# A two-layer hybrid encoder step: expert rows fetched by indirect transfers from device memory, expert outputs kept slot by slot, residual and last norm token-major

## The diff under test

- **In.** After the second norm of layer 1, PE turns `hT` token-major (`turn_h`), ACT copies it to `h_tok`, and SP writes it to a device-memory tensor `h_rows`. For each pass DVE still makes `pick`, now in bfloat16; PE multiplies it by the tokens' numbers (`slot_tokens`, 10 matmuls of 2 columns), DVE turns that into 160 integers `idx`, and POOL issues two indirect transfers of 80 rows of 4 KB each (`gather`). PE turns the rows back feature-major (`turn_gathered`, 16 transposes), and ACT and DVE split them into `hg`. For the next pass POOL issues them after its fifth hidden block; PE turns them among the down blocks.
- **Out.** y of each pass is turned to slots as before, kept in `y_slots`, and written by POOL to `y_rows[pass]`, without gates. POOL waits for that write. Before, 15 transfers of zeros fill `y_rows` in layer 0.
- **Sum.** `pos` gives for each token the slots of its two choices. During the last pass POOL fetches the row of the choice that lies in an earlier pass for all tokens, and multiplies and adds it to `x_tok` (15 operations of 1024 columns among its hidden blocks); after the last pass it fetches the other choice's rows, and DVE adds them (`add_high`).
- **Gates and routing.** The multiplication by the gates on POOL, `rbc`, `pickT`, the scatter and the residual per pass go; the softmax of the two gates moves behind the first pass's fetch.
- **Residual and last norm.** `xT` is turned token-major (`turn_x`), and so is the layer's gate (`g2_row`); the norm's sums come from ACT's square with accumulation per token, and five transfers write y.
- **Weights.** The first expert's blocks 0 and 1 are fetched before the routing table is known (pass 0 always starts with expert 0), and split before the passes' table.

The diff, cut to its core:

```diff
@@ sync
-                    sp.wait_ge(table_ready, 1)
+                    ffn_fill(0, None, range(2))
+                    for t in range(TILES):
+                        sp.wait_ge(h_turned, 2 * (t + 1))
+                        sp.dma_start(scratch["h_rows"][tok(t), :], h_tok[0:ROWS[t], t, :]).then_inc(h_written, 16)
+                    sp.wait_ge(table_ready, 1)
...
-                        ffn_fill(it, expert)
+                        ffn_fill(it, expert, range(2, FB + KD))
+                        after = sp.value_load(etab[0:1, ds(it + 1, 1)], min_val=0, max_val=NEXP - 1)
+                        ffn_fill(it + 1, after, range(2))
@@ gpsimd
+                if L == 0:
+                    for n in range(MAX_PASS):
+                        pool.dma_start(scratch["y_rows"][n], t_in["c_zero"]).then_inc(y_cleared, 16)
...
+            def gather():
+                for c in range(2):
+                    G.indirect_dma_start(h_gathered[:, c, :], None, h_rows[:, :],
+                                         bass.IndirectOffsetOnAxis(ap=idx[:, c:c + 1], axis=0)).then_inc(h_full, 16)
+            pool.wait_ge(y_cleared, 16 * MAX_PASS)
+            pool.wait_ge(h_written, 16 * TILES)
+            pool.wait_ge(idx_evac, 1)
+            gather()
...
+            def expert_pass(it, add_low=None):
                 for f in range(FB):
-                    pool.wait_ge(sg_ready, it * FB + (2 * FB + f + 1))
-                    G.tensor_tensor(sge[f % 2], sge[f % 2], gcomp, ALU.mult).then_inc(e_gated, 1)
                     pool.wait_ge(hid_high, it * FB + (f + 1))
+                    if f == 4:
+                        pool.wait_ge(idx_evac, it + 2)
+                        pool.wait_ge(hg_turned, it * KD + KD)
                     G.tensor_tensor(hidE[:, f, 1, :], hide[f % 2], hidE[:, f, 0, :].bitcast(FP), ALU.subtract)\
                         .then_inc(hid_ready, 1)
+                    if f == 4:
+                        gather()
+                    if add_low and f >= 3:
+                        add_low(f - 3)
...
+                pool.wait_ge(y_kept, it * KD + KD)
+                out = pool.dma_start(y_rows[ds(it, 1)].rearrange("n c p d -> p (n c) d"), y_slots[:, :, :])
...
+                    pool.wait_ge(y_written, it * 16 + 16)
...
+            with pool.Fori(0, final) as it:
+                expert_pass(it)
+            pool.wait_ge(pos_ready, 1)
+            for t in range(TILES):
+                row_of_choice(0, t, low_rows[0:ROWS[t], t, :], low_full)
+            expert_pass(final, add_low)
+            for t in range(TILES):
+                row_of_choice(1, t, high_rows[t][0:ROWS[t], :], high_full[t])
@@ tensor
+                            if f == 2:
+                                slot_tokens(it + 1)
-                        gather(it + 1)
-                        pe.wait_ge(hid_ready, it * FB + 3 * FB)
...
-                        for d in range(KD + 2):
...
-                            if d >= 2:
-                                scatter(d - 2)
+                        for d in range(KD):
+                            if d >= 2:
+                                pe.wait_ge(yc_ready, it * KD + (d - 1))
+                            unit(4 + d % 2, FB + d, 0, FLO, lambda k: hidE[:, k], True, False, hid_there if d == 0 else None)
                             if d == 0:
+                                turn_gathered(it + 1, 0)
+                                turn_gathered(it + 1, 1)
+                            unit(4 + d % 2, FB + d, 1, FB - FLO, lambda k: hidE[:, FLO + k], False, True,
+                                 (lambda k: hid_there(FLO + k)) if d == 0 else None)
+                            if d:
+                                to_tokens(d - 1)
+                            if 1 <= d < KD - 2:
+                                turn_gathered(it + 1, d + 1)
+                        turn_gathered(it + 1, KD - 1)
+                        to_tokens(KD - 1)
@@ scalar
+                        def keep(d):
                             act.wait_ge(ytok_ready, it * KD + (d + 1))
+                            A(y_slots[:, :, d * P:(d + 1) * P], ps[0:CH, 6 + d % 2, 0:2 * P].rearrange("p (c n) -> p c n", c=2),
+                              ACT.Copy).then_inc(y_kept, 1)
@@ vector
+            def add_high(t):
+                r = ROWS[t]
+                dve.wait_ge(high_full[t], 16)
+                rows = high_rows[t][0:r, :]
+                ch.link(V.scalar_tensor_tensor(rows, rows, gate_f[0:r, 1, t:t + 1],
+                                               g2_row[0:r, t // SAMPLE, :], ALU.mult, ALU.mult))
+                dve.wait_ge(low_added, t + 1)
+                V.tensor_tensor(x_tok[0:r, t, :], x_tok[0:r, t, :], rows, ALU.add).then_inc(x_done, 1)
...
+            dve.wait_ge(fin_loaded, 16)
+            for t in range(3):
+                add_high(t)
+            roots(0)
+            scaled(0)
+            scaled(1)
+            for t in range(3, TILES):
+                add_high(t)
+            roots(1)
+            for t in range(2, TILES):
+                scaled(t)
```

More of the change, by code:

```diff
@@ new lines, in _, with slot_tokens @@
+                    for i in range(7, 2 * TILES):
+                        turn_h(i)
+                    def slot_tokens(n):
+                        pe.wait_ge(pick_ready, n + 1)
+                        for c in range(2):
+                            for t in range(TILES):
+                                last = mm(ps[0:CH, 7, 256 + 2 * c:258 + 2 * c], pick[:, t, c * CH:(c + 1) * CH], tokid[:, t, :],
+                                          start=(t == 0), stop=(t == TILES - 1))
+                        last.then_inc(idx_ready, 1)
@@ new lines, in _ @@
+                    pe.wait_ge(tokid_ready, 1)
+                    slot_tokens(0)
+                    for j in range(4, 2 * TILES):
+                        if j < 8:
+                            pe.wait_ge(h_turned, j + 3)
+                        else:
+                            pe.wait_ge(x_turned, j - 3)
+                        t, g = j % TILES, j // TILES
+                        turn(10 + j, lambda q: xT[:, 4 * g + q, tok(t)], ROWS[t], ident[:, :])
+                    for j in range(4):
+                        pe.wait_ge(x_turned, 7 + j)
+                        s, g = divmod(j, 2)
+                        for q in range(4):
+                            k = M_G2 + 4 * g + q
+                            last = mm(ps[:, 2 + j % 4, q * P:(q + 1) * P], mod[:, L, k, s:s + 1].to_broadcast([P, P]), ident[:, :],
+                                      start=True, stop=True)
+                        last.then_inc(turn_ready, 1)
@@ L1592, in _ @@
                         high(j, 1)
-            squares(2 * DEPTH, passes * KD + (xu(DEPTH - 1, "out") - KD))
-            root(2 * DEPTH)
+            A(sv[:, 1, :], sv[:, 0, :], ACT.Sqrt)
+            for a, b in TAIL:
+                for t in range(a, b):
+                    r = ROWS[t]
+                    act.wait_ge(x_done, t + 1)
+                    A(low_rows[0:r, t, :], x_tok[0:r, t, :], ACT.Square, accum_out=msq[0:r, t:t + 1]).then_inc(tok_squared, 1)
+                act.wait_ge(tail_v, b)
+                A(sv[:, 1, a:b], sv[:, 0, a:b], ACT.Sqrt).then_inc(tail_root, 1)
         @block.vector
@@ L2014, in _ @@
+                    V.tensor_copy(etab[:, MAX_PASS + 1:MAX_PASS + 2], cumm[:, NEXP - 1:NEXP]).then_inc(table_ready, 1)
                     dve.wait_ge(table_ready, 1)
+                    for j, w in ((1, 1), (0, 0), (0, 1)):
+                        low(0, j, w)
+                    ch.link(V.tensor_tensor(ex, lg, first, ALU.subtract))
+                    for k in range(KD):
+                        gathered_low(0, k)
+                    V.tensor_scalar(start_at, start_at, float(CAP), None, ALU.mult).then_inc(rexp_in, 1)
@@ new lines, in _ @@
+                    for c in range(2):
+                        ch.link(V.tensor_tensor(here, place_of, pos_f[:, c, :].unsqueeze(2).to_broadcast([P, TILES, NEXP]),
+                                                ALU.is_equal))
+                        ch.link(V.tensor_tensor(here, here, ga, ALU.mult))
+                        last = V.tensor_reduce(gate_f[:, c, :], here, AX.X, ALU.add)
+                        if c == 0:
+                            ch.link(last)
+                    last.then_inc(pos_ready, 1)
```

495 lines of the change are left out of this document (266 added, 229 removed).

## The computation

```python
def moe_ffn(h, router_w, router_b, wg, wu, wd):
    tok = h.reshape(-1, d)
    logits = (tok @ router_w).astype(jnp.float32) + router_b.astype(jnp.float32)
    top_val, top_idx = lax.top_k(logits, TOP_K_EXPERTS)
    wts = jax.nn.softmax(top_val, axis=-1)
    gate = jnp.sum(jax.nn.one_hot(top_idx, N_EXPERTS, dtype=jnp.float32) * wts[..., None], axis=1)
    out = jnp.zeros_like(tok)
    for e in range(N_EXPERTS):
        out = out + gate[:, e:e + 1].astype(tok.dtype) * swiglu(tok, wg[e], wu[e], wd[e])
    return out.reshape(bsz, t_new, d)
# in the layer:  x = x + g2 * f      after both layers:  rms_norm(x, final_norm_g)
```

## The kernel as it stood

| | |
|---|---|
| median of 3 runs | 2547.82 us (2547.38 to 2607.53) |
| the profiled execution | 2552.74 us, span 2550.9 us |
| PE, DVE, ACT, POOL busy | 94%, 56%, 36%, 19% of the span |
| transfers | 300 MB, mean 118 GB/s |
| first expert unit begins | 1764 us after the span's start |
| 8 passes, until the last unit's end | to 2520.6 us |

### Profiler output for the unedited kernel

One profiled execution on the slowest core, in us unless ns is written; L12 is line 12 of the kernel. 1 busy time (PEld: TensorE's weight loads), 2 busy tenths in 40 slices (PEclk: granted clock), 3 DMA queues, 4 the chain that ended last, 5 costly groups with the idle time before them and its releaser, 6 DMA issues.

```text
span 2550.9 us, 44323 instructions
## 1 busy us (share of the span) xinstructions
PE 2394.0 (94%) x17028; PEld 2235.9 (88%) x17028; DVE 1438.1 (56%) x2680; ACT 910.3 (36%) x1763; POOL 479.1 (19%) x334
## 2 busy tenths in 40 slices
PE   6998998999799999989899899988999999999996
PEld 3998996679799999989799766878999999999996
DVE  3687804534766566433292353443676676666666
ACT  2224312312321112232332132134665665665663
POOL 3333420003000000023334000211231231231230
PEclk8898998979899999989999896986999999999997
DMA  6343210012454454212222000203554554554552
GB/s 246 123 138 133 85 67 13 1 38 91 166 159 140 147 174 134 79 61 70 96 83 83 17 13 13 74 19 136 187 199 156 186 200 161 186 196 159 187 197 90
DMA packets 54165, 299.97 MB, mean 118 GB/s; under 512 B 6486, under 2 KB 6976, under 8 KB 34848
## 3 DMA queue, kind: packets, MB, share of 16 engines
q1 hardware_dynamic: 51616, 290.39, 33.0%
q0 software_dynamic: 2432, 7.94, 1.1%
HBM read 291.81 MB, written 6.49 MB: 117 GB/s over the span
## 4 chain that ended last, share of the span: by engine, by line
PE 54%; issue 36%; DVE 4%; POOL 3%; ACT 2%; DMA 2%; DVEq 0%; SPq 0%; POOLq 0%; ACTq 0%
PE ps L1169 22%; PE ps L859 9%; PE ps L798 6%; PE ps L1149 3%; PE ps L1208 3%; PE ps L736 2%; POOL slotsR L638 2%; PE ps L1019 2%; PE ps L1003 1%; PE ps L979 1%; DMA pp<-in_ada_w 1%; DVE gT L1677 1%; PE ps L1127 1%; PE ps L1153 1%; DMA slots<-in_gate_w 0%
## 5 line engine op out<-in xcount | busy, mean ns | idle before, releaser
L859 PE MATMUL ps<-hH,slotsR 128*128 128x272 f32 x1536 | 292.3, 289 | 3.9 <-ACT oT L1380 3.9
L638 POOL TENSOR_TENSOR slotsR<-slots,slotsR 128x1024 fp32r<-128x1024 f32 x64 | 157.0, 2475 | 668.2 <-ACT slotsR L1327 668.2
L1232 PE MATMUL ps<-hR,wR 128*128 128x272 f32 x2064 | 269.8, 295 | 7.5 <-DVE wR L2115 7.5
L1232 PEld LDWEIGHTS ps<-hR,wR 128*128 128x128 f32 x2064 | 268.8, 194 | 7.9 <-issue 7.9
L859 PEld LDWEIGHTS ps<-hH,slotsR 128*128 128x128 f32 x1536 | 244.6, 190 | 4.5 <-issue 4.5
L1169 PE MATMUL ps<-hg,wR 128*128 128x320 f32 (+1 forms) x1536 | 223.7, 307 | 4.9 <-DVE wR L2039 4.9
L1169 PEld LDWEIGHTS ps<-hg,wR 128*128 128x128 f32 x1536 | 220.3, 205 | 5.3 <-DVE wR L2039 5.3
L859 PE MATMUL ps<-hL,slotsR 128*128 128x272 f32 x768 | 224.1, 292 | 0.0
L638 POOL TENSOR_TENSOR slotsR<-slots,wz 128x1000 fp32r<-128x1000 f32 x36 | 92.1, 2582 | 676.7 <-ACT wz L1327 676.7
L798 PE MATMUL ps<-wz,hH 128*128 128x250 f32 (+1 forms) x720 | 207.3, 288 | 12.1 <-DVE hL L1630 6.7
L798 PE MATMUL ps<-slotsR,hH 128*128 128x250 f32 (+1 forms) x720 | 206.0, 286 | 0.0
(11 more groups left out here) (337 smaller groups left out, 5011.3 us busy)
## 6 DMA issues: line engine op xcount, KB each, us to landing
slots<-in_moe_gu_w SPq DMA_DIRECT2D x90, 1024.0 KB, 4.9
slots<-in_moe_down_w SPq DMA_DIRECT2D x64, 704.0 KB, 4.1
pp<-in_ada_w SPq DMA_DIRECT2D x80, 512.0 KB, 4.2
slots<-in_gate_w SPq DMA_DIRECT2D x24, 1024.0 KB, 4.9
slots<-in_ffn_gu_w SPq DMA_DIRECT2D x22, 1024.0 KB, 6.7
slots<-in_z_w SPq DMA_DIRECT2D x18, 1000.0 KB, 5.0
slots<-in_ffn_down_w SPq DMA_DIRECT2D x16, 704.0 KB, 5.7
slots<-in_out_w SPq DMA_DIRECT2D x8, 1024.0 KB, 4.8
```

Source lines behind the costliest of these rows:

```text
L638: G.tensor_tensor(low_part[:, c], raw[:, c], high[:, c].bitcast(FP), ALU.subtract).then_inc(pw_split, 1)
L859: last = mm(ps[:, 2 * out_pair + a, 0:HALF], w[:, c], r[:, n], start=(k == i == 0), stop=(k == KD - 1 and i == 2))
L1232: last = mm(ps[:, 2 * out_pair + h, 0:HALF], (w or wR[:, buf])[:, a, k * P:(k + 1) * P], rhs(k, b)[:, c], start=(first and k == 0 and i == ...
```

## Timing with the edit

The edit saved 6.2% of the run time.

The changed kernel takes **2389.48 us** (median of 4 runs, 2384.32 to 2398.86) against 2547.6 of the kernel before on the same chip: ratio 0.9375, 95% interval 0.9339 to 0.9412. The forecast was 2389. That the number was met to the microsecond is luck: errors of about 14 us each cancelled. Two of them are worth more than the number: the passes were better than forecast, and the last pass was 15 us worse, for a reason that a row of the trace before already pointed to.

A forecast was written before the change was run, and what follows sets the result against it. PE was taken to set the pace. First unit 1764.03 - 33, seven periods of 78.1, last pass 76.6 and 38 behind it gave a span of 2392.3; with 1.8 around it, less 4.9, 2389 us; range 2345 to 2440.

The forecast's parts named there:

- first unit: Before the passes: gates' rows and gather go, splits move ahead; start 33 us earlier, give or take 8, near 1731.
- seven periods: Inner passes: 78.1 us each, from 71.7 of PE work, 3.5 idle and 2.9 lost to the clock.
- last pass, to the last unit's end: Last pass: 71.7 of PE work, 2.9 of slow start and 2 of POOL running behind, 76.6 us.
- behind the last unit: After the last unit: y's write, fetch, DVE's sums, norm and output take 38 us, 7.7 more than before.
- PE's work: Each pass: gate/up units, down blocks, turns and slot products keep PE busy for 71.7 us.
- The pass's end: End of every pass: block 1's transfer chain leaves PE idle for 3.5 us (bounds 0 and 4.5); the slower clock costs 2.9.
- rival of no slow start: Pass's end: the gap closes or is too short for the clock to fall; total 2352 to 2366, chance 0.18.
- a longer idle stretch than before, so the same fall: Pass's end: 3.5 idle exceeds the earlier 1.27 and 1.62 together, so the clock falls to 0.50 again, costing 2.9 us.
- POOL pays, DVE doesn't: Last pass: POOL's 15 additions (37 us) slow only POOL beside DVE's splits; the pass grows by at most 2 us.
- rival that has DVE stop for POOL: Last pass: DVE stands still during POOL's additions, 13 us more, total 2402; chance 0.05.
- the 2.9 of a slow start: Start of each pass: PE's first units run at a lower clock after the idle gap, losing 2.9 us.
- The cover that was named: Write of y: POOL waits until about 9 us after the last unit, its next hidden block comes at 10 or later; no cost.

The follow-up runs named there:

- run 1: Changed kernel with POOL's 15 operations of the last pass cut to 8 of 1024 columns: median 2378.35 us, ratio 0.9353 to the kernel before.
- run 2: Changed kernel with POOL's 15 last-pass operations replaced by fills with zeros of 2048 columns: median 2369.89 us, ratio 0.9308 to the kernel before.
- run 3: Changed kernel with the earlier choice's rows multiplied and added by DVE behind the last pass, not POOL: 2371.84 us, ratio 0.9319 to the kernel before.
- run 7: Changed kernel with each pass's two indirect transfers replaced by plain ones of fixed rows: 2397.12 us, ratio 0.9404 to the kernel before.
- run 4: Changed kernel with the next pass's block 1 fetched into its own buffer, not block 17's slot: 2372.82 us, ratio 0.9323 to the kernel before.
- run 6: Changed kernel with the next pass's block 1 transfer waiting for block 18's split instead of block 17's: 2425.03 us, ratio 0.9526 to the kernel before.
- run 5: Changed kernel with earlier rows added by DVE behind the last pass and block 1 in its own buffer: 2358.21 us, ratio 0.9264 to the kernel before.

## Looking back

### Why the prediction was right, and where it was not

The sum was made against a span of 2392.3; the profiled one is 2382.6. By its own steps:

| step | forecast | measured |
|---|---|---|
| first unit | 1731 | 1717.0 |
| seven periods | 7 x 78.1 = 546.7 | 7 x 76.06 = 532.4 |
| last pass, to the last unit's end | 76.6 | 91.7 |
| behind the last unit | 38 | 41.5 |

The errors are -14.0, -14.3, +15.1 and +3.5, together -9.7. That the profiled execution lies 5.2 below the median, where that of before lay 4.9 above, adds the 10 that make the medians meet. The range and the direction rest on the steps that held; the last digits are luck.

- **The passes: mechanism right.** PE's work was put at 71.7 and is 72.45. Nothing else got in: in the inner passes no wait of PE for the hidden block's low part or for the gathered rows; POOL's issue 1.00 where 0.75 was the lower bound. The transfers are busy for 0.71 at 248 GB/s, above the forecast 0.65 and still no bound.
- **The pass's end: right place, sizes too large.** I put 3.5 of idle time and 2.9 for the clock. The idle time is 2.7 (75.14 - 72.45), with ACT waiting 2.4 for block 1's transfer as expected, where it had waited 1.86. The clock costs 0 in three of the seven periods, about 1.5 in three and 2.4 in the first, 0.9 in the mean. So the rival of no slow start came true in four of the seven passes that begin behind this gap, and the step "a longer idle stretch than before, so the same fall" failed in them. Neither the step nor the rival holds as a rule: over the six profiles with this gap of 1.98 (the changed kernel twice, runs 1, 2, 3 and 7) the clock fell behind it in 29 of 42 passes, from three of seven to all seven. Runs 4 and 6 give the two ends: never behind 0.97, always behind 5.1.
- **The front: most of the error is not the change's.** The stretches before and behind the end of the second layer's output product, of the kernel before and then of the changed one:

```profile
1634.00:1685.00 51.00, 50.89 (x384) 50.72 (x384) 16.17 (x33) 10.33 (x14) 15.23 (x7) 0.94 0.18 64
1685.00:1764.00 79.00, 61.31 (x265) 48.47 (x264) 29.73 (x92) 30.15 (x56) 0.00 (x0) 0.64 0.14 54
```

```profile
1625.10:1673.50 48.40, 48.40 (x386) 48.40 (x387) 16.04 (x33) 10.31 (x13) 15.24 (x7) 1.00 0.26 89
1673.50:1717.00 43.50, 33.13 (x208) 23.54 (x206) 24.50 (x90) 28.06 (x57) 2.43 (x3) 0.82 0.44 163
```

  The stretch that the change rewrites shrank by 35.5; 33 was forecast. The other 11.5 lie ahead of it, in work that did not change, 2.6 of them in an output product that ran at 1.00 of the clock here and at 0.94 there. How far apart single executions lie is seen in all nine profiles of the changed kernel and its variants: this product begins anywhere from 1624.1 to 1634.8 (1634.1 in the kernel before), the first unit 91.8 to 93.7 later (129.9 before), so at 1717.0 to 1728.4. From this product's start on, its own clock included, the front is 36 to 38 shorter, 3 to 5 more than forecast; the rest of the 14 is the spread of what lies ahead, for which the forecast had no term.
- **The last pass: the step that failed** is "POOL pays, DVE doesn't". It was read off POOL's shortest and longest hidden operation and off DVE's splits beside POOL; but the operations there are short, so they say little about 2.5 us. The rival that has DVE stop for POOL had 0.05 and +13 against the forecast 76.6; measured are +15.1. The mechanism costs more than that: this pass began at the full clock, so it had no use for the 2.9 of a slow start, and run 1, which began likewise, took 71.8. POOL's operations cost 19.9 us here, where the sum had 2 for them. The rule of the Trainium skill that was set aside ("SBUF — State Buffer", section "Who interferes with whom": a DVE instruction with both inputs in SBUF and a GpSimd instruction that reads SBUF take turns on one port) is borne out by run 2, with its exception for GpSimd instructions that only write. That the later of the two stands still for the other's whole length is not shown here. And the trace before had a row for it. The same line of DVE sums in two earlier stretches, by line (ns: shortest, median, longest), and DVE's and POOL's timelines in the second of them:

```profile
L1677 DVE SCALAR_TENSOR_TENSOR oT<-pp,csil,oT x98: 1276/1279/1285, 664.3 to 1032.9; 128x1024 f32<-128x1024 f32 x98
L1677 DVE SCALAR_TENSOR_TENSOR gT<-pp,csil,gT x42: 1271/1280/3368, 70.6 to 200.1; 128x1024 f32<-128x1024 f32 x42
```

```profile
122.34 4.56 DVE L1677 SCALAR_TENSOR_TENSOR gT<-pp,csil,gT 128x1024 f32<-128x1024 f32 x2
```

```profile
119.02 5.60 POOL L638 TENSOR_TENSOR slotsR<-slots,wz 128x1000 fp32r<-128x1000 f32 x2 [12.80 <-ACT wz L1327]
```

  The same operation on the same shape takes 1.28 at its median, and 3.37 at its longest, only in the stretch in which POOL's operations of 1000 columns run. The median hid it; the longest showed it. The mechanism's price could be read there before the run, at 2 us an overlap.
- **Behind the last unit: 3.5 too little.** DVE's list held the splits of a next block that nobody used, with the last two sums of y behind them, and the first of these splits waited for its transfer. Run 4, which takes that transfer away, ends in 37.3. But runs 1 and 2 keep the transfer and end in 38.3 and 38.6, as forecast: the split waits 2.7 for it there and 4.9 here, and DVE's last sum of y ends 2.7 behind the last unit in run 1 and 5.0 here. So most of the 3.5 goes with the late splits of the last pass too: they stay long up to 2332, and the transfers of blocks 0 and 1 are then issued 2.0 us apart and not 3.2. The chain itself (write, fetch, 2.5 a tile) was as put, to about 1 us. The wait in question in run 1, then in the changed kernel, and the chain behind it:

```profile
2331.32 1.23 DVE L2108 TENSOR_TENSOR w_extra<-slots,w_extra 128x1024 fp32r<-128x1024 f32 x1 [2.66 <-ACT w_extra L1600]
```

```profile
2342.11 1.23 DVE L2108 TENSOR_TENSOR w_extra<-slots,w_extra 128x1024 fp32r<-128x1024 f32 x1 [4.89 <-ACT w_extra L1600]
...
2345.79 0.32 DVE L2224 TENSOR_TENSOR yT<-ps,yT 128x160 f32<-128x160 f32 x1
...
2357.55 1.28 DVE L2302 SCALAR_TENSOR_TENSOR high_rows<-high_rows,qk,g_row 128x1024 f32<-128x1024 f32 x1 [10.08 <-DMA high_rows<-y_rows,pos]
...
2376.42 3.66 DVE L2322 SCALAR_TENSOR_TENSOR x_tok<-x_tok,sv,fin_row 128x1024 f32<-128x1024 f32 x3
```

- **The write of y:** put at 4, it takes POOL 8.9 of waiting in a pass, until about 14 us behind the last unit and not 9. The cover that was named did not hold: ACT has the first hidden block ready 2.3 to 3.9 us before POOL is free. It costs nothing all the same, since there are two buffers for hidden blocks; no wait of PE or DVE for POOL shows in the inner passes.

### What to carry to other kernels

Before work is moved to an idle engine, look for the longest of each operation that runs beside that engine's long ones, not the mean or the median: one row of 1271/1280/3368 showed that DVE would pay for POOL's time. Where a bound engine loses part of its work, follow each transfer whose start hangs on a late step of the same stage; it may become the stage's end, as here, where a buffer of its own brought 2.4 us a pass for a wait that became 1.0 shorter, because the clock then stayed up. And check a total that comes out right term by term.

### What the runs showed of the hardware

- An indirect fetch of 80 rows of 4 KB held POOL for 1.00 us, a plain transfer of the same 320 KB for 0.54 (run 7); the two landed alike (4.0 us each ahead of the first unit; 6.1 and 6.6 as the median over the run).
- The same idle time of PE, 1.98, is followed by a granted clock of 0.72 over 6 us around the pass's start in some passes and of 1.00 in others of the same execution (lower in 29 of 42 passes over six profiles); behind 0.97 the first 32 matmuls took 4.38 or 4.39, as at the full clock, in 14 of 14 passes (runs 4 and 5), behind 5.1 they took 5.86 to 6.83 in 7 of 7 (run 6). Why the clock falls behind some of the middle ones stays open.
- A fill with zeros on POOL of 2048 columns (1.81 us) did not lengthen DVE's splits of two SBUF operands (1.22), while multiplications and sums of 1024 columns on POOL (1.89 to 3.49 us) did, to up to 3.47. DVE's sums with one operand in PSUM stayed at 0.31 to 0.33 beside them.
